# A mixer without fp32 matmuls, with the pool branch's running sums on GpSimd, in an encoder block on eight cores

## What was changed

- The fp32 matmuls go. The low-rank forget input is computed into 128 rows and split into bf16 parts, so that the forget product is one bf16 matmul with the channels on the partitions. VectorE forms the sums inside a chunk with a scan, ScalarE the decays, and the decayed keys are transposed back by 16 TensorE transposes.
- The k slab comes before the second v slab.
- The running sums of the pool branch go from VectorE to GpSimd, behind its issue of slabs 8 and 9 of the pass.
- In chunks 0 to 3 two output-gate projections stand between update and state read; chunks 4 to 7 are interleaved with the up-projections of the pool and memory branches. The head norm is done in two halves, and the multiply by gng moves into the copy of the state's output.

The diff is cut to its core; the places where a removed block is left out are marked as other cuts are.

```diff
 def mixer_slabs():
...
+    slabs = [("w_in", 0, 8, ((c0, 512),)) for c0 in (3600, 0, 3088, 1024, 512, 1536, 2048, 2560)]
+    for i, up, nk, jgs in ((1, "up_pool", 4, (0,)), (2, "up_xattn", 4, (0,)), (1, "up_pool", 4, (1,)),
+                           (2, "up_xattn", 4, (1,)), (0, "up_gla", 8, (0, 1))):
+        for jg in jgs:
             slabs += [("w_in", 0, 8, ((4112 + i * 1024 + jg * 512, 512),)), (up, 0, nk, ((jg * 512, 512),))]
     return slabs + [("w_o", 0, 8, ((0, 512),)), ("w_o", 0, 8, ((512, 512),))]
...
+            def window_sums(u, g):
+                pool.wait_ge(act_done, A["p", u, g])
+                if u == 0 and g == 0:
+                    pool.wait_ge(const_in, 16 * 6)
+                n = 16 + U
+                src = pT_ext[:, g, :]
+                for s in range(g + 1):
+                    w = 1 << s
+                    dst = (plA, plB)[s % 2]
+                    if s:
+                        pool.wait_ge(pool_done, G["window", u, g, s - 1])
+                    elif g:
+                        pool.wait_ge(pool_done, G["mixed", u, g - 1])
+                    pool.tensor_tensor(out=dst[:, 2 * w - 1:n], in0=src[:, 2 * w - 1:n], in1=src[:, w - 1:n - w],
+                                       op=ALU.add).then_inc(pool_done, G.tick("window", u, g, s))
+                    src = dst
+                other = (plA, plB)[(g + 1) % 2]
+                pool.wait_ge(pool_done, G["window", u, g, g])
+                pool.tensor_scalar(out=other[:, 16:n], in0=src[:, 16:n], scalar1=0.5 ** (g + 1), scalar2=0.0,
+                                   op0=ALU.mult, op1=ALU.add).then_inc(pool_done, G.tick("mean", u, g))
+                if u == 0:
+                    pool.wait_ge(pool_done, G["mean", u, g])
+                    pool.tensor_tensor(out=other[:, 16:32], in0=src[:, 16:32], in1=invc[:, g, :], op=ALU.mult).then_inc(
+                        pool_done, G.tick("mean", u, g))
+                pool.wait_ge(pool_done, G["mean", u, g])
+                pool.tensor_tensor(out=mixedT[:, g, :], in0=other[:, 16:n], in1=pT_ext[:, g, 16:n],
+                                   op=ALU.subtract).then_inc(pool_done, G.tick("mixed", u, g))
+            sums_due = {}
+            for m in range(ntiles):
+                for h in range(2):
+                    sums_due[phase[m, "mix", h] + 8] = (2 * m + h, (0, 1))
+                    sums_due[phase[m, "mix", h] + 9] = (2 * m + h, (2, 3))
...
-                    mk = mm(bk[0][0:16, :], wflow[:, k, :], hT[:, k, c0:c0 + U], k == 0, k == 7)
+                    mk = mm(bk[0][:], wflow[:, k, :], hT[:, k, c0:c0 + U], k == 0, k == 7)
...
-                    mm(bk[bank][:], flow_aug[0:17, b * 128:(b + 1) * 128], wfu_aug[0:17, :], True, True).then_inc(
+                    mm(bk[bank][:], wfu[:, b * 128:(b + 1) * 128], fparts, True, True).then_inc(
...
+                def keys_t(p, bank):
+                    for b in (2 * p, 2 * p + 1):
+                        for hh in range(4):
+                            mk = pe.transpose(psum16((4 + bank) % 8)[:, ((b % 2) * 4 + hh) * 128:((b % 2) * 4 + hh + 1) * 128],
+                                              ktT[:, hh, b * 128:(b + 1) * 128], identb[:])
+                    mk.then_inc(pe_done, P.tick("ktr", u, p))
                 def pool_map(g, bank):
-                    pe.wait_ge(dve_done, V["mixed", u, g])
+                    pe.wait_ge(pool_done, G["mixed", u, g])
...
-                wv, iv = next_slab()
-                pe.wait_ge(*slot_fill(iv))
+                wk, ik = next_slab()
+                pe.wait_ge(*slot_fill(ik))
                 after("v", u, 1, 0)
-                project_t(7, wv, 0, "v", 0, 1)
+                project(7, wk, 0, "k", 0)
                 read_memory(1, 6)
                 after("av", u, 0)
                 scores(3, 2, 3)
                 after("v", u, 2, 0)
-                project_t(5, wv, 1, "v", 1, 1)
+                project(5, wk, 1, "k", 1)
                 probs_t(2, 0)
                 after("v", u, 3, 0)
-                project_t(4, wv, 2, "v", 2, 1)
+                project(4, wk, 2, "k", 2)
+                pe.wait_ge(dve_done, V["ktT", u, 0])
+                project(7, wk, 3, "k", 3)
+                P["slab used", ik] = P.n
+                read_memory(2, 1)
+                wv, iv = next_slab()
+                pe.wait_ge(*slot_fill(iv))
+                pe.wait_ge(dve_done, V["ktT", u, 1])
+                project_t(5, wv, 0, "v", 0, 1)
+                probs_t(3, 2)
+                pe.wait_ge(dve_done, V["ktT", u, 2])
+                project_t(4, wv, 1, "v", 1, 1)
+                after("av", u, 1)
+                read_memory(3, 3)
+                pe.wait_ge(dve_done, V["ktT", u, 3])
+                project_t(7, wv, 2, "v", 2, 1)
+                keys_t(0, 0)
+                after("av", u, 2)
+                keys_t(1, 1)
                 after("v", u, 0, 1)
-                project_t(7, wv, 3, "v", 3, 1)
+                project_t(5, wv, 3, "v", 3, 1)
                 P["slab used", iv] = P.n
...
+                after("PT", u, 3)
                 pool_map(0, 2)
                 after("av", u, 3)
                 pool_map(1, 3)
...
+                pool_map(2, 6)
+                after("v", u, 1, 1)
+                pool_map(3, 4)
...
+                def read_state(c):
+                    bank = 2 + c % 2 if c < 4 else 2
+                    if c < 2:
+                        after("pm", u, c)
                     else:
...
+                        pe.wait_ge(dve_done, V["oT", u, c - 2 if c < 4 else 2 if c == 4 else c - 1])
                     for hh in range(4):
                         if hh % 2 == 0:
                             after("st16", u, c, hh // 2)
                         for e in range(2):
-                            mk = mm(bk[7 - c % 2][:, (hh * 2 + e) * 64:(hh * 2 + e + 1) * 64],
+                            mk = mm(bk[bank][:, (hh * 2 + e) * 64:(hh * 2 + e + 1) * 64],
                                     state16[:, c % 2, hh, e * 128:(e + 1) * 128], qT[:, hh, c * 64:(c + 1) * 64], True, True)
                     mk.then_inc(pe_done, P.tick("O", u, c))
...
+                def head_squares(half):
+                    pe.wait_ge(dve_done, V["st32", u, 4 * half + 3, 3])
+                    after("osq", u, 4 * half + 3)
+                    for hh in range(4):
+                        for e in range(2):
+                            mk = mm(bk[hh // 2][:, (hh % 2) * 256:(hh % 2 + 1) * 256].rearrange("p (b t) -> p b t", b=2),
+                                    ones_bf[:], osq[:, 2 * half:2 * half + 2, 2 * hh + e, :], e == 0, e == 1)
+                        if hh % 2:
+                            mk.then_inc(pe_done, P.tick("oss", u, half, hh // 2))
+                gslabs = [next_slab(), next_slab()]
+                def output_gate(i):
+                    wg, ig = gslabs[i // 4]
+                    if i % 4 == 0:
+                        pe.wait_ge(*slot_fill(ig))
+                    if i == 0:
+                        after("pm", u, 3)
+                    elif i == 1:
+                        after("v", u, 3, 1)
+                    elif i == 2:
+                        after("pm", u, 2)
+                    elif i == 3:
+                        after("v", u, 2, 1)
+                    else:
+                        after("sg", u, i - 4)
+                    project(4 + i % 4, wg, i % 4, "g", i)
+                    P["slab used", ig] = P.n
+                upslabs = {}
+                def up(n):
+                    src, nk = ((mixedT, 4), (xqT, 4), (mixedT, 4), (xqT, 4), (sgT, 8), (sgT, 8))[n // 4]
+                    jj = n % 4
+                    bz, by = (4, 6, 3)[n % 3], (5, 7)[n % 2]
+                    if jj == 0:
+                        upslabs[n // 4] = next_slab(), next_slab()
+                    (wrg, ig), (wru, iu) = upslabs[n // 4]
+                    if n < 2:
+                        after("sg", u, 4 + 2 * n)
+                    elif n == 2:
+                        pe.wait_ge(dve_done, V["oT", u, 3])
+                    else:
+                        after("sig", u, n - 3)
+                    if jj == 0:
+                        pe.wait_ge(*slot_fill(ig))
+                    for k in range(8):
+                        mk = mm(bk[bz][:], wrg[:, k, jj * 128:(jj + 1) * 128], hT[:, k, c0:c0 + U], k == 0, k == 7)
+                    mk.then_inc(pe_done, P.tick("z", u, n))
+                    P["slab used", ig] = P.n
+                    if jj == 0:
+                        pe.wait_ge(*slot_fill(iu))
+                    if n < 2:
+                        after("sg", u, 5 + 2 * n)
+                    else:
+                        pe.wait_ge(dve_done, V["gate", u, n - 2])
+                    for k in range(nk):
+                        if n == 16 and k % 2 == 0:
+                            pe.wait_ge(dve_done, V["og", u, 1, k // 2])
```

(219 more changed lines are left out.)

330 lines of the change are left out of this document (101 added, 229 removed).

## The program it belongs to

```python
def gla_chunked(q, k, v, log_a):      # chunks of 64 frames, 4 heads
    ...
    b = jnp.cumsum(to_chunks(log_a.astype(jnp.float32)), axis=3)
    b_end = b[:, :, :, -1:, :]
    kt = (kc.astype(jnp.float32) * jnp.exp(b_end - b)).astype(v.dtype)
    decay = jnp.exp(b_end[:, :, :, 0, :]).astype(v.dtype)

    def step(state, inp):
        q_c, k_c, v_c, d_c = inp
        state = d_c[..., None] * state + jnp.einsum('bhck,bhcv->bhkv', k_c, v_c)
        o = jnp.einsum('bhck,bhkv->bhcv', q_c, state)
        return state, o
    ...

def token_mixing(h, mem, ...):
    q, k, v, g_out, f_low, p_in, xq, gates = jnp.split(h @ w_in, idx, axis=-1)
    f = (f_low @ w_fu + b_f).astype(jnp.float32)
    log_a = (jax.nn.log_sigmoid(f) / GLA_GATE_TEMP).reshape(B, S, GLA_HEADS, GLA_HDK)
    o = gla_chunked(q, k, v, log_a).reshape(B, S, GLA_HEADS, GLA_HDV)
    o = rms_norm(o, gla_norm_g.reshape(GLA_HEADS, GLA_HDV)).reshape(B, S, GLA_DV)
    y_a = (o * jax.nn.silu(g_out)) @ w_up_gla
    y_b = multiscale_pool(p_in, w_pool, pool_scale) @ w_up_pool   # trailing means over 2/4/8/16 frames, minus the frame
    y_c = memory_cross_attention(xq, rms_norm(mem, mem_norm_g), w_mem_kv) @ w_up_xattn
    gt = jax.nn.sigmoid(gates.reshape(B, S, N_BRANCH, D_MODEL))
    merged = gt[:, :, 0] * y_a + gt[:, :, 1] * y_b + gt[:, :, 2] * y_c
    return merged @ w_o

def reference(x, mem, ...):
    x = x + 0.5 * rms_norm(swiglu(rms_norm(x, ffn1_pre_g), ffn1_w_in, ffn1_w_out), ffn1_post_g)
    x = x + rms_norm(token_mixing(rms_norm(x, mix_pre_g), mem, ...), mix_post_g)
    x = x + 0.5 * rms_norm(swiglu(rms_norm(x, ffn2_pre_g), ffn2_w_in, ffn2_w_out), ffn2_post_g)
    return rms_norm(x, final_g)
```

## Baseline

| | |
|---|---|
| time, median of 3 runs | 3389.99 us (3345.79 to 3902.8) |
| the profiled execution | 3348.84 us, its slowest core's span 3347.2 us |
| TensorE busy | 3222.4 us (96%), mean granted clock 0.994 |
| VectorE, ScalarE, GpSimd busy | 1333.5, 1250.1, 194.6 us |
| TensorE busy in 350 to 375 us (state loop of the first pass) | 19.68 of 25 us |
| TensorE busy in 425 to 435 us (weights awaited), clock | 6.58 of 10 us, 0.66 |
| TensorE's longest wait in total | ScalarE's state copy, 32.6 us |
| one ScalarE table load | 1.28 us |

### Profiler output for the unedited kernel

How to read it: one execution, slowest core, us unless ns; L and a number is a source line. 1 busy time by engine, 2 the same in 40 slices (tenths; PEclk the granted TensorE clock), 3 DMA queues, 4 the chain that set the end, 5 groups by cost and what they waited for, 6 DMA issues and landing times.

```text
span 3347.2 us, 47047 instructions; the slowest of 8 cores (3329.5 to 3347.2 us)
## 1 busy us (share of the span) xinstructions
PE 3222.4 (96%) x16032; PEld 1519.9 (45%) x16352; DVE 1333.5 (40%) x1945; ACT 1250.1 (37%) x2433; POOL 194.6 (6%) x372
## 2 busy tenths in 40 slices
PE   5999989999999999999999999999999999999998
PEld 2444434444444444444444454544444444444443
DVE  2125545422412555541241255553133136565313
ACT  4115436322411545531241263543133136363313
POOL 0000000000000000000000000000000000000000
PEclk9999999999999999999999999999999999999999
DMA  9899982677533323232362333333244242423223
GB/s 201 194 229 193 192 229 85 168 187 182 173 135 120 142 94 142 94 133 89 116 213 80 139 120 115 126 119 115 76 168 154 73 160 83 163 89 133 100 75 140
DMA packets 76011, 463.24 MB, mean 138 GB/s; under 512 B 9073, under 2 KB 9457, under 8 KB 32130
## 3 DMA queue, kind: packets, MB, share of 16 engines
q0 software_dynamic: 52992, 354.61, 36.3%
q1 hardware_dynamic: 22786, 105.60, 8.9%
HBM read 445.65 MB, written 72.35 MB: 155 GB/s over the span
## 4 chain that ended last, share of the span: by engine, by line
PE 88%; issue 3%; DMA 3%; DVE 3%; ACT 3%; DVEq 0%; ACTq 0%; SPq 0%; POOL 0%; POOLq 0%
PE ps L479 86%; DVE state L1579 2%; PE ps L485 1%; DMA wring<-w_in 1%; ACT hbuf L1308 1%; DMA wring<-up_gla 1%; DMA xres<-x 0%; DMA wscr<-wring 0%; PE ps L761 0%; ACT state L1277 0%; ACT dump L1012 0%; ACT uT L1169 0%; DVE hbuf L1334 0%; ACT ps L1291 0%; ACT uT L1295 0%
## 5 line engine op out<-in xcount | busy, mean ns | idle before, releaser
L479 PE MATMUL ps<-hT,wring 128*128 128x512 bf16 x8247 | 1872.0, 380 | 24.4 <-ACT uT L1295 5.7
L479 PEld LDWEIGHTS ps<-hT,wring 128*128 128x128 bf16 x8448 | 818.0, 98 | 1013.1 <-issue 60.8
L479 PE MATMUL ps<-wring,uT 128*128 128x512 bf16 x3261 | 719.0, 379 | 3.5
L1399 DVE TENSOR_TENSOR uT<-satmp,ps 128x512 bf16<-128x512 f32 x352 | 241.8, 687 | 921.8 <-PE ps L479 874.3
L1054 ACT ACTIVATE satmp<-ps 128x512 f32<-128x512 f32 x352 | 209.7, 597 | 850.5 <-PE ps L479 846.7
L479 PEld LDWEIGHTS ps<-wring,uT 128*128 128x128 bf16 x3328 | 325.1, 98 | 389.3
L457 POOL DMA_DIRECT2D wring<-wscr x307 | 162.0, 528 | 2551.4 <-PE ps L479 2323.8
L1345 DVE TENSOR_TENSOR ybuf<-ps,gbuf 128x512 f32<-128x512 f32 x192 | 132.0, 691 | 396.1 <-ACT dump L1005 393.3
L1005 ACT ACTIVATE dump<-ps 128x512 bf16<-128x512 f32 x192 | 114.7, 598 | 457.4 <-PE ps L479 454.1
L479 PE MATMUL ps<-uT,wring 128*128 128x512 bf16 x1004 | 252.0, 382 | 9.3 <-DMA wring<-up_gla 4.4
L1301 ACT ACTIVATE satmp<-ps 128x512 f32<-128x512 f32 x192 | 113.8, 597 | 387.5 <-PE ps L479 139.4
(11 more groups left out here) (100 smaller groups left out, 1686.7 us busy)
## 6 DMA issues: line engine op xcount, KB each, us to landing
wring<-wscr POOLq DMA_DIRECT2D x245, 1024.0 KB, 5.9
wscr<-wring SPq DMA_DIRECT2D x47, 1024.0 KB, 14.4
wring<-w_in POOLq DMA_DIRECT2D x35, 1024.0 KB, 18.2
wring<-wscr POOLq DMA_DIRECT2D x28, 768.0 KB, 4.4
wring<-wscr POOLq DMA_DIRECT2D x34, 512.0 KB, 4.1
xres<-x SPq DMA_DIRECT2D x32, 512.0 KB, 7.5
y<-xres SPq DMA_DIRECT2D x32, 512.0 KB, 6.0
wring<-w_out POOLq DMA_DIRECT2D x8, 1024.0 KB, 14.4
```

What stands on the lines that cost most here:

```text
L479: return pe.matmul(out, lhsT=lhsT, rhs=rhs, start=start, stop=stop)
L1399: dve.tensor_tensor(out=uT[:, j, h * U:(h + 1) * U], in0=satmp[:, i % 2, :], in1=psb[(base + 2 * (i % 3) + 1) % 8][:], op=ALU.mult).then_i ...
```

## Timing with the edit

Slower: a run takes 1.1% more time than it did.

The changed kernel takes 3383.97 us (median of 4, lowest 3381.71) against 3368.28 us (median of 4, lowest 3345.79). In some executions, of every kernel here, the cores of one die run at a lower granted clock and take longer; the medians in this document include these, the ratios and the profiles leave them out. The ratio is 1.0111, with an interval of 1.0092 to 1.0131: slower by 1.1%, or about 36 us between the two profiled executions (3385.13 against 3348.84 us).

The account below looks back on a forecast made before the run. The prediction took TensorE as the bound (3222 of 3347 us busy). Gains of 8.4 + 8.5 us less waits left 2 us per pass, about 15 us over seven passes: 3332 us, range 3275 to 3385.

Parts of the forecast that it names:

- TensorE's saving: Mixer pass: fp32 sums and decays (6.7 us) and cheaper forget products (2.6 us) go, key transposes cost 0.9 us; net 8.4 us.
- The state loop: Mixer chunks: 3.57 us per chunk against about 2.5 us of work; hiding the chain recovers 8.5 us per pass.
- VectorE ahead of the fifth state: After chunk 3: eight norm and gate multiplies and two gates precede state 4; TensorE waits 6.5 us per pass.
- The waits in the three chunks after it: Chunks 5 to 7: VectorE's gates sit before the states; 3 us of waiting per pass.
- the first head squares: Mixer pass: TensorE waits 1 us before the first head squares.
- the second head squares: Mixer pass: TensorE waits 1 to 2 us after the second head squares, 1.5 us in the sum.
- The sums on GpSimd: Pool sums of groups 2 and 3: 11 operations, 9.6 us before TensorE wants them; 3 us of waiting taken.
- The 6 us wait: Pool sums on GpSimd: the wait if its adds take 1.96 times as long, the skill page's ratio.
- The clock: Long waits lower TensorE's clock: named only in the strongest other side, with no term in the per-pass sum.
- its worst case: Strongest other side: 2 us GpSimd operations, 12 us waiting per pass, lower clock; about 3430 us. Slower by over 2%: 0.07.
- The first pass: First mixer pass: held by weight loads, gains nothing, so only seven passes gain.
- the forecast's own sum of +2 us: Per mixer pass: 8.4 + 8.5 - 6.5 - 3 - 1 - 1.5 - 3 = 2 us gained.

## Afterwards

### Why the prediction was wrong

The prediction was 3332 us, slightly faster, within 3275 to 3385; the kernel became 1.1% slower, against the direction forecast. That 3384 us still lies just inside the range, and within the 2% that was given a chance of 0.81, is luck: the sum had no term for the largest loss.

**The main cause.** The rebuilt mixer does less TensorE work and hides its state chain, but it opens two holes in each of the eight mixer passes. TensorE waits 5.7 us on average (45.6 us in all) for GpSimd's running sums, and another 5.1 us (52.7 us in all, with the shorter waits for the same copy) for the fifth state. At each of the 16 holes the clock goes to 1.2 instead of 2.4 GHz and stays there for some us after work has come back. With the sums issued one weight slab earlier the kernel took 3333.8 us; with VectorE's norm multiplies spread over four chunks it took 3340.7 us; with both it took 3295.0 us (one timing), where the changed kernel took 3384 us and the kernel before 3349 us. The mean granted clock of the slowest core was 0.994 before and 0.981 after, 0.987 with either edit and 0.993 with both. So the two holes cost 89 us, and the rest of the change is worth about 54 us. Closing either hole is enough to turn the sign: the ratio to the kernel before is 0.9955 (0.9935 to 0.9974) with the sums earlier and 0.9976 (0.9964 to 0.9988) with the norm spread, instead of 1.0111.

**Step by step, per pass (traces of the third of eight):**

- *TensorE's saving, forecast 8.4 us.* The stretch from the first projection of the forget input to the first pool map went from 61.9 to 55.5 us: 6.4 us. The instructions got shorter by more than was forecast: 6.9 us of sums and decays went, 0.90 us of transposes came, and a forget product fell from 1.05 to 0.21 us, where the forecast took 0.86 us, the price of another product, for the old one. But TensorE now waited 0.41, 0.78 and 1.63 us for VectorE and ScalarE, where it waited for neither before. It only arrived earlier: ScalarE ended the copy behind the 1.63 us wait 27.1 us into this stretch, and 26.7 us into it before.
- *The state loop, forecast a gain of 8.5 us.* Right in mechanism: a chunk with two projections takes 4.33 us, which is its work, where the old one took 3.57 us with one. In the kernel before, the eight chunks ran from their first update to the end of their last read (the rows below; a read takes 0.33 us), 28.3 us, while update, projection and read are 8 x 2.60 us of work. So it lost 7.5 us, a little less than forecast.

```profile
1183.59 0.73 PE L479 MATMUL ps<-uT 64*128 64x256 bf16 x6
...
1211.53 0.28 PE L479 MATMUL ps<-uT,state 128*128 128x64 bf16 x4 [0.51 <-ACT state L1277]
```

- *VectorE ahead of the fifth state, forecast 6.5 us.* It was 5.5 us (5.13 + 0.41). The waits in the three chunks after it, forecast at 3 us, were about 2 us; the first head squares, forecast at 1 us, were 1.1 us; the 1.5 us after the second head squares did not appear.
- *The sums on GpSimd, forecast 3 us.* It was 5.4 us (5.7 us on average), a mis-sized term. The forecast had 9.6 us for eleven operations: at VectorE's 0.70 us they would take 7.7 us, at twice that they end 6 us late, and 3 us is halfway. They took 12.9 us, and the first of them started 2.1 us after the k slab was done (1169.3 to 1171.41), not at once, for GpSimd was still at the sums of groups 0 and 1 and then had its slab load to issue. A 527-element add took 1.07 us against VectorE's 0.70 us. The Trainium skill's GPSIMD Engine Reference (section Performance versus the Vector engine) gives a ratio of 1.96 for 2048 elements; here it was 1.53, and the measurement decides. The 6 us wait that the prediction worked out from that ratio was nearly met by luck, since the late start made up for the shorter operations.
- *The clock, forecast nothing in the sum.* This is the step that failed. The prediction named low clocks after long waits, but only in its worst case, with 12 us of waiting per pass. Its own example said more: in the first pass of the kernel before, waits of only 3.6 and 4.4 us for weights each had the clock fall, and a projection behind the first took 3.4 instead of 1.73 us. The holes here have over 5 us. The stretch behind the first took 6.84 us where it took 4.78 us with the hole filled by useless matmuls (2.1 us). Behind the second a projection took 3.10 us instead of 1.73, and the state read some 0.2 us more (1.6 us). The run with the norm spread agrees with that: its wait shrank from 5.5 to 0.2 us and two chunks grew by 0.8 us each, 3.6 us net, but it gained 43 us, or 5.4 us per pass, 1.8 us more. In all, the low clock costs 3.7 us per pass, or about 30 us over eight passes, most of the 36 us by which the kernel became slower. Filling the first hole made the kernel 15 us faster although it added work.
- *The first pass, forecast no gain, as it is held by weight loads.* From its first forget projection to that of the second pass it took 191.4 us after 190.7, so it lost only 0.7 us, in spite of both holes.

The measured terms add up to 6.4 + 7.5 - 5.5 - 2 - 1.1 - 5.4 - 3.7 = -3.8 us, close to the 4.1 us by which the third pass got longer (176.7 to 180.8). In the forecast's own sum of +2 us, either of the two missed terms turns the sign alone: with 3.7 us for the clock it comes to -1.8 us, with 5.7 us for GpSimd's wait to -0.8 us, with both to -4.5 us. The other misses, of up to 2 us each, cancel by luck.

### What to carry to other kernels

When a change moves elementwise work to the engine that also issues the weight loads, work out when its queue reaches that work and when the consumer wants the last result; here one position in the load order was worth 50 us. Look for single holes of several microseconds in the busiest engine, and not only for the total of its waits: the waits for the state copy rose by 20 us (32.6 us in 64 to 52.7 us in 32), and spreading the work behind the one long wait gained 43 us. Price such a hole with its low-clock stretch (here about 2 us on top of 5). When side work and a loop-carried step are on the same engine, spread the side work over several iterations, so that the step does not queue behind all of it.

### What the hardware showed that was not expected

- TensorE's granted clock fell from 2.4 to 1.2 GHz in a hole of 5.4 us in which GpSimd was the only other engine near full use, and the stretch from 1185 to 1190 us ran wholly at 0.50, after work had resumed. The length of the hole alone does not say when the clock falls: it left 1.00 after 1183 us, over 4 us into this hole, and after 1217 us, about 2 us into the one that began at 1215.4.
- It can fall without a long hole. In the second pass of the run with both edits, TensorE's longest wait in the 5 us up to 525 us was 1.4 us, it was busy for 3.44 of them, and then its clock was 0.50 from 525 to 528 us:

```profile
520.00:525.00 5.00, 3.44 (x19) 1.36 (x17) 1.31 (x4) 4.81 (x8) 3.37 (x5) 1.00 0.16 29
525.00:530.00 5.00, 4.97 (x16) 1.94 (x17) 0.35 (x1) 2.37 (x4) 0.00 (x0) 0.66 1.04 245
```

- In the kernel before, with state waits of 0.5 us every 3.6 us, TensorE was busy for only 3.42 to 4.77 us of each 5 us from 1185 to 1215 us, and the clock stayed at 1.00. No run here shows what tells this case from the one above.
- GpSimd's scaling of 512 fp32 elements took 0.62 us with VectorE idle and 1.40 us at 1168.03, beside VectorE's multiply of two SBUF tensors (1.37 us, elsewhere 1.23 us). The Trainium skill's GPSIMD Engine Reference (section Specifications) says that the two engines share their SBUF interfaces and contend when VectorE has two SBUF inputs; by that, the trace agrees. With the sums earlier, beside more of VectorE's work, GpSimd's last subtraction of a group took 1.47 us on average against 1.27 us. No run here separates this contention by itself.
